# Six of the twelve pieces of the modulation rows: VectorE multiplies and adds the slices of w_ada, TensorE sums over the partitions

**Profile.** One profiled execution on the slowest core, in us unless ns is written; L12 is line 12 of the kernel. 1 busy time (PEld: TensorE's weight loads), 2 busy tenths in 40 slices (PEclk: granted clock), 3 DMA queues, 4 the chain that ended last, 5 costly groups with the idle time before them and its releaser, 6 DMA issues.

```text
span 1863.7 us, 25641 instructions
## 1 busy us (share of the span) xinstructions
PE 1713.2 (92%) x8081; PEld 1386.4 (74%) x8082; DVE 894.3 (48%) x1179; ACT 581.0 (31%) x807; POOL 377.1 (20%) x507
## 2 busy tenths in 40 slices
PE   6899999999997388989846999999999999999997
PEld 2577778898886166767735887888888788888885
DVE  1412115555545555435266585474657763544222
ACT  2511125232222334423130353252436441322110
POOL 0000000111211442241101122232223222221211
PEclk9999999999998688989956999999999999999999
DMA  9553433443533614243234558474757772622111
GB/s 323 196 180 111 152 121 98 112 111 89 121 74 63 203 46 137 79 147 113 79 147 173 194 210 306 135 293 179 279 200 279 288 271 96 227 84 85 56 56 34
DMA packets 140470, 286.39 MB, mean 154 GB/s; under 512 B 13904, under 2 KB 72320, under 8 KB 140416
## 3 DMA queue, kind: packets, MB, share of 16 engines
q1 hardware_dynamic: 109872, 186.02, 30.2%
q0 software_dynamic: 30544, 99.64, 15.7%
HBM read 235.27 MB, written 58.20 MB: 157 GB/s over the span
## 4 chain that ended last, share of the span: by engine, by line
PE 38%; DMA 4%; DVE 4%; issue 3%; DVEq 1%; ACT 0%; POOL 0%; POOLq 0%
PE bank L1422 12%; PE bank L1424 11%; PE bank L1423 11%; PE bank L1417 2%; DMA acc<-out_dram,aidx 2%; DMA out_dram<-acc,sidx 2%; PE bank L1482 1%; DVE wi_l L1282 1%; PE bank L1446 1%; DMA xg<-h_scratch,idx 0%; DVE acc L1591 0%; DVE xT_l L1568 0%; DVE wo_l L1286 0%; DVEq L1270 0%; DVE ysb L1588 0%
## 5 line engine op out<-in xcount | busy, mean ns | idle before, releaser
L1422 PE MATMUL bank<-wi_h,xT_h 128*128 128x512 f32 x752 | 298.6, 397 | 8.4 <-issue 6.7
L1424 PE MATMUL bank<-wi_h,xT_l 128*128 128x512 f32 x752 | 294.6, 392 | 0.0
L1423 PE MATMUL bank<-wi_l,xT_h 128*128 128x512 f32 x752 | 294.5, 392 | 0.0
L345 PE MATMUL bank<-hT_h,w_h 128*128 128x512 f32 x512 | 204.0, 398 | 0.0
L347 PE MATMUL bank<-hT_h,w_l 128*128 128x512 f32 x512 | 199.6, 390 | 0.0
L346 PE MATMUL bank<-hT_l,w_h 128*128 128x512 f32 x512 | 199.6, 390 | 0.0
L1422 PEld LDWEIGHTS bank<-wi_h,xT_h 128*128 128x128 f32 x752 | 142.1, 189 | 37.8 <-issue 9.6
L1424 PEld LDWEIGHTS bank<-wi_h,xT_l 128*128 128x128 f32 x752 | 141.9, 189 | 30.1
L1423 PEld LDWEIGHTS bank<-wi_l,xT_h 128*128 128x128 f32 x752 | 142.2, 189 | 28.3
L1282 DVE TENSOR_TENSOR wi_l<-wi,wi_h 128x1024 fp32r<-128x1024 f32 x128 | 150.4, 1222 | 12.5 <-ACT wi_h L1300 6.0
L1422 PE MATMUL bank<-wo_h,hidT_h 128*128 128x512 f32 x376 | 151.2, 402 | 3.7 <-DVE hidT_l L1574 3.7
(11 more groups left out here) (225 smaller groups left out, 3031.2 us busy)
## 6 DMA issues: line engine op xcount, KB each, us to landing
wi<-in_moe_w_in_dram SPq DMA_DIRECT2D x128, 512.0 KB, 6.3
wo<-in_moe_w_out_dram SPq DMA_DIRECT2D x64, 512.0 KB, 5.4
w1r<-in_conv_w_pw_dram SPq DMA_DIRECT2D x32, 512.0 KB, 4.1
uv<-in_w_ada_dram SPq DMA_DIRECT2D x6, 2048.0 KB, 8.5
ada<-in_w_ada_dram SPq DMA_DIRECT2D x6, 2048.0 KB, 9.2
u_scratch<-u_st POOLq DMA_DIRECT2D x32, 256.0 KB, 2.6
uv<-u_scratch SPq DMA_DIRECT2D x64, 128.0 KB, 4.6
v_scratch<-uv POOLq DMA_DIRECT2D x64, 128.0 KB, 3.8
```

Source lines behind the costliest of these rows:

```text
L345: pe.matmul(ps, a_h, b_h, start=first, stop=False)
L1422: pe.matmul(ps, a_h, b_h, start=first, stop=False)
L1423: pe.matmul(ps, a_h, b_l, start=False, stop=False)
L1424: return pe.matmul(ps, a_l, b_h, start=False, stop=last)
```

**Starting point.**

- time, median of 3 runs: 1867.47 us
- time of the profiled execution: 1866.07 us
- its span: 1863.7 us
- mean granted TensorE clock: 0.95
- TensorE busy, share of the span: 92%
- VectorE busy: 48%
- ScalarE busy: 31%
- GpSimd busy: 20%
- 199 to 243 us: TensorE, VectorE, ScalarE busy: 44.00, 6.53, 6.03 us
- 800 to 850 us: TensorE, VectorE, GpSimd busy: 44.50, 18.69, 23.08 us
- modulation matmuls in all: 192 records, 0.592 us each

**Computes.**

```python
mods = jnp.einsum('bd,lde->lbe', jax.nn.silu(c), w_ada) + b_ada[:, None, :]   # D = 1024, 6 rows of 1024
sh1, sc1, g1, sh2, sc2, g2 = jnp.split(mods[i], 6, axis=-1)
h = modulate(rms_norm(x, norm_mix_g[i]), sh1, sc1)
a, g = jnp.split(h @ w_pw1 + b_pw1, 2, axis=-1)        # pointwise 1, then GLU
u = a * jax.nn.sigmoid(g)
u = depthwise_conv31(u) + b_dw
u = layer_norm(u, ln_g, ln_b)                          # over the channels
y = jax.nn.silu(u) @ w_pw2 + b_pw2
x = x + g1 * y
h = modulate(rms_norm(x, norm_ffn_g[i]), sh2, sc2)
x = x + g2 * grouped_moe(h, ...)
```

**Modification.** In C = 1 to 6, VectorE computes for each partition the sum over k of w_ada[k, partition, :] times silu(c)[k, partition] times D in eight dependent steps, four ahead of the first GLU product of that C and four behind it. TensorE then makes one matmul of `ones_mean` (all elements 1/D) with the 128x512 result, which sums over the partitions. The first six pieces stay as they were. In the back, the eight semaphores for the arrival of the odd v buffers become one, on which GpSimd waits for all eight loads before its first addition.

```diff
--- before.py
+++ after.py
@@ -137,6 +137,8 @@
                 vec_rows = fb("vec_rows", [6 * KD, P])
                 cols = fb("cols", [P, 2 * KD])
                 csil = fb("csil", [P, KD])
+                csil_d = fb("csil_d", [P, KD])
+                part = fb("part", [P, H])
                 small = fb("small", [P, 3, TT])
 
                 uv = uv_flat[:].rearrange("p (r g n) -> p r g n", r=2, g=FP)
@@ -153,6 +155,7 @@
                 vec_full, vec_done, csil_done, csbc_done = fs("vec_full"), fs("vec_done"), fs("csil_done"), fs("csbc_done")
                 ada_in = [fs(f"ada_in{i}") for i in range(2)]
                 mods_full, mods_row = fs("mods_full"), fs("mods_row")
+                part_step = fs("part_step")
                 row_t, cols_done = fs("row_t"), fs("cols_done")
                 ones_done, sel_done = fs("ones_done"), fs("sel_done")
                 rows_in, gain_done = fs("rows_in"), fs("gain_done")
@@ -341,6 +344,12 @@
                         last = pe.matmul(ps[:], csil_bc[:, k, :], ada[n % 2][:, k, :], start=(k == 0), stop=(k == KD - 1))
                     last.then_inc(mods_full, 1)
 
+                def fold_mods(pe, n):
+
+                    pe.wait_ge(part_step, KD * (n - 5))
+                    pe.wait_ge(mods_row, n - 1)
+                    pe.matmul(ps_z[n % 2][:], ones_mean[:], part[:], start=True, stop=True).then_inc(mods_full, 1)
+
                 def product(pe, ps, a_h, a_l, b_h, b_l, first, last):
                     pe.matmul(ps, a_h, b_h, start=first, stop=False)
                     pe.matmul(ps, a_h, b_l, start=False, stop=False)
@@ -407,7 +416,7 @@
                         pointwise1(pe, C, 1, 0, with_x=2 if last_c else None)
                         pointwise1(pe, C, 1, 1, with_x=2 if last_c else None, k0=4)
                         if 1 <= C < KD - 1:
-                            mods(pe, C + 5)
+                            fold_mods(pe, C + 5)
                     for cc in range(KD):
                         C = KD + cc
                         pointwise1(pe, C, 0, 0, with_x=None if cc else 3)
@@ -560,6 +569,17 @@
                     dve.tensor_tensor(mod_rows[j // 2][:, (j % 2) * H:(j % 2 + 1) * H], ps_z[n % 2][:], bada[n % 2][:],
                                       ALU.add).then_inc(mods_row, 1)
 
+                def gemv(dve, n, k0, k1):
+                    for k in range(k0, k1):
+                        if k == 0:
+                            dve.wait_ge(ada_in[n % 2], 32 * (n // 2 + 1))
+                            dve.wait_ge(mods_full, n)
+                            dve.tensor_scalar(part[:], ada[n % 2][:, 0, :], csil_d[:, 0:1], None, ALU.mult).then_inc(part_step, 1)
+                        else:
+                            dve.wait_ge(part_step, KD * (n - 6) + k)
+                            dve.scalar_tensor_tensor(out=part[:], in0=ada[n % 2][:, k, :], scalar=csil_d[:, k:k + 1], in1=part[:],
+                                                     op0=ALU.mult, op1=ALU.add).then_inc(part_step, 1)
+
                 def split_h(dve, b, k):
                     s_t = KD * b + k
                     dve.wait_ge(hf_done, s_t + 1)
@@ -620,6 +640,8 @@
                     dve.tensor_copy(vec[:], ps_t[0][:, 0:6 * KD]).then_inc(vec_done, 1)
                     dve.wait_ge(csil_done, 1)
                     dve.tensor_copy(csil_bc[:], csil[:].unsqueeze(2).to_broadcast([P, KD, P])).then_inc(csbc_done, 1)
+                    dve.tensor_scalar(csil_d[:], csil[:], float(D), None, ALU.mult).then_inc(ones_done, 1)
+                    dve.wait_ge(ones_done, 1)
                     dve.wait_ge(consts, 6)
                     dve.tensor_copy(ones_hl[:], hl_f32).then_inc(ones_done, 1)
                     dve.tensor_reduce(sel[:], ident[:].rearrange("p (a c) -> p c a", c=GC), AX_X, ALU.add).then_inc(sel_done, 1)
@@ -640,7 +662,11 @@
                         split_h(dve, 0, k)
                     for C in range(KD):
                         w1_lo(dve, 2 * C + 2)
+                        if 1 <= C < KD - 1:
+                            gemv(dve, C + 5, 0, 4)
                         glu(dve, 2 * C)
+                        if 1 <= C < KD - 1:
+                            gemv(dve, C + 5, 4, KD)
                         if C == 0:
                             mods_to_row(dve, 4)
                             for k in range(KD):
@@ -733,7 +759,7 @@
                 ss2, r2, m2 = (small[:, i, :] for i in range(3))
                 w2r = ybuf
 
-                v_in = [[bs(f"v_in{r}_{k}") for k in range(KD)] for r in range(2)]
+                v_in = [[bs(f"v_in0_{k}") for k in range(KD)], [bs("v_in1")] * KD]
                 w2_in = [bs(f"w2_in{i}") for i in range(TT)]
                 w2_scaled, w2h_done, w2l_done = bs("w2_scaled"), bs("w2h_done"), bs("w2l_done")
                 vsum_step, qsum_step = bs("vsum_step"), bs("qsum_step")
@@ -795,12 +821,12 @@
 
                     for k in range(1, KD):
                         if k == 1:
-                            pool.wait_ge(v_in[q % 2][0], 16 * (q // 2 + 1))
+                            pool.wait_ge(v_in[q % 2][0], (16 if q % 2 == 0 else 16 * KD) * (q // 2 + 1))
                             if q >= 2:
                                 pool.wait_ge(mean_full, q)
                         else:
                             pool.wait_ge(vsum_step, NSUM * (q - 1) + k - 1)
-                        pool.wait_ge(v_in[q % 2][k], 16 * (q // 2 + 1))
+                        pool.wait_ge(v_in[q % 2][k], (16 if q % 2 == 0 else 16 * KD) * (q // 2 + 1))
                         pool.tensor_tensor(vsum[:], vt[:, q % 2, 0, :] if k == 1 else vsum[:], vt[:, q % 2, k, :],
                                            ALU.add).then_inc(vsum_step, 1)
 
```

**After the run.** Change in run time: -1.8%.

The changed kernel takes 1834.16 us (median of 4 runs, 1830.06 to 1837.03), beside 1867.62 us before (1867.41 to 1868.94). The medians lie 33.5 us apart; the ratio is 0.9819 with a 95% interval of 0.9802 to 0.9836. The profiled execution took 1830.06 us, the fastest of the four, with a span of 1828.3 us against 1863.7.

The account below looks back on a forecast made before the run. The prediction took TensorE, without idle time in the first half of the first convolution loop, as the bound there: 1867.5 less 33.9 for passes plus 5.0 (4.7 arrivals, 0.3 small operations) gives 1838.6 us, range 1831 to 1846.

Parts of the forecast that it names:

- that term: First convolution loop: six pieces for channel blocks 1 to 6 lose 14 of 16 TensorE passes at 0.404 us, removing 33.9 us.
- VectorE would bring no wait: First convolution loop: eight steps a piece, about 6 us, fit VectorE's idle 9.1 and 6.3 us; no new TensorE wait.
- the predicted 4.7 us: Fourth position block: joining eight arrival semaphores delays GpSimd's sum until the last load lands, adding 4.7 us.
- the step that was named: Fourth position block: GpSimd's sum over channel blocks, on the path before its row scale and VectorE's h; 4.7 us later.
- the second position block pays nothing: Second position block: the joined semaphore should cost nothing, its loads landing while GpSimd still scales w_pw2.
- the small new operations: Allowance of 0.3 us added to the time for small operations that the change brings.
- The sum of 1838.6 us: Whole kernel: forecast time, 1867.5 - 33.9 + 5.0 = 1838.6 us.

**Why the time came out as predicted, and where terms were off.**

**The main cause of the 33.5 us: 84 TensorE passes left a loop in which TensorE never waits.** In 199 to 243 us TensorE is busy 44.00 of 44.00 us before and after. Each of the six pieces took 16 passes, the sum over partitions that replaced it takes 2, and the period of a block fell from 28.64 to 22.66 us. From the transposes of the second x to the first depthwise matmul of the last channel block, which holds the loop, it took 501.5 us before and 465.8 after: 35.8 us less. With the passes cut and no VectorE steps at all, that stretch took 465.7 us: the gain in the loop is the passes', wholly.

**The size of that term was 1.9 us too small.** The prediction took 33.9 us off, from 6.46 us for 16 passes (0.404 each), and let 0.4 us a piece stay for the changeover to the products. It had read the 6.46 us from the start of the piece to the recorded start of the next product. That product is recorded to start 0.64 us before its successor (214.50 and 215.14 us), where products normally start 0.227 us apart; put back to that spacing it starts at 214.91. So the 16 passes and the changeover last 6.87 us (208.04 to 214.91), and in the changed kernel 2 passes and the changeover last 0.86 us (213.69 to 214.55, read the same way). The period fell by 5.98 us for 14 passes, which is 0.427 us a pass, and leaves almost nothing for the changeover. The prediction's division had booked time of the passes as changeover. Six times 5.98 is 35.9.

**That VectorE would bring no wait was right.** The prediction said eight steps of at most 0.75 us, about 6 us a piece, in idle time of 9.1 and 6.3 us. They took 0.48 and seven times 0.75 us, and idle times of 6.4 and 3.3 us are left. With every step done twice, the period moved by 0.01 us.

**The joined semaphore cost about the predicted 4.7 us, by the step that was named.** GpSimd's sum for the fourth position block starts with the last of eight loads, 10.8 us after the first issue in place of 5.7. In the kernel before with this edit alone, the stretch from the h (TensorE's input for the router) behind GpSimd's third sum to the h behind its fourth grew by 5.0 us, from 72.25 to 77.23. The whole kernel took 1872.8 us against 1869.5, ratio 1.0021 (1.0011 to 1.0031), which is 3.9 us and can be 2.1 to 5.8. With the eight semaphores put back the change took 1830.0 us against 1834.2, and the stretch 73.4 against 77.1 us. So the joined semaphore gives back about an eighth of the loop's gain.

In the changed kernel TensorE's idle time before that h grew by more, from 5.50 to 13.58 us, while the h itself came only 4.8 us later in its stretch. The other 3.3 us is TensorE having finished its 300 recorded matmuls of the stretch earlier: they took 66.75 us before at a granted clock of 0.91, and 63.47 us at 0.96. The h does not wait for the last of them but for loads, GpSimd and VectorE. Such an idle time must not be read as the price.

**That the second position block pays nothing was right.** From the first mean to the h behind the third sum, where the second block is summed, it took 126.8 us before and 126.2 to 126.7 in the three kernels with the joined semaphore.

**What the sum lacked is the handover to the back stage.** From the first depthwise matmul of the last channel block to the first mean it took 33.4 us before and 29.9 us after. Three parts of it can be read: 16.89 and 16.11 us up to the last eviction of the convolution (granted clock 0.85 and 0.89), 11.45 and 11.05 us from there to the issue of the first v load, and 5.10 and 2.77 us from the issue to the first mean. The last part is most of the difference. The answers for the first v load alone, before and after (SPq is SyncE's queue):

```profile
L757 SPq DMA_DIRECT2D vt<-v_scratch x1: 376/376/376, 608.9 to 608.9; - x1
DMA to landing us min/median/max: 5.1/5.1/5.1
```

```profile
L783 SPq DMA_DIRECT2D vt<-v_scratch x1: 377/377/377, 572.9 to 572.9; - x1
DMA to landing us min/median/max: 2.7/2.7/2.7
```

TensorE's first mean waits for this load:

```profile
PE bank L886 <- DMA vt<-v_scratch: 13.9, 1, 13.9
```

That wait was 16.6 us before. In the kernel before with the joined semaphore alone the load landed after 4.2 us, and the wait was 15.7. In the other three kernels, all with fewer passes, it landed after 2.7 to 2.8 us, and the wait was 14.1 to 14.3. In the two kernels with all passes, the instruction queue moves one packet of 0.02 MB between this issue and the first mean:

```profile
q8 instruction: 1, 0.02, 1.2%
```

In the four kernels with fewer passes, whose programs are shorter (25473 to 25577 recorded instructions against 25641), none falls there. Whether that packet delays the load, no run isolated. So 1.6 to 3.5 us of the gain (against the kernel before with the joined semaphore, and against the kernel before) are located but have no shown cause. The prediction also added 0.3 us for the small new operations; the runs cannot show it, as the start up to the transposes of the second x took 79.0 and 80.2 us in kernels without them and 79.7 to 79.9 us with them.

The account of the profiled execution: +0.9 at the start, -35.8 in the loop, -3.5 at the handover, -0.5 up to the third sum, +4.8 to the fourth, +0.6 to the router, -1.9 to the end, together -35.4 us. It was the fastest of four; the median lies 4.1 us above it. The sum of 1838.6 us was 4.4 us over the measured 1834.2: the passes account for 1.9 us of that and the handover for up to 3.5, and scatter behind the front, which moved the last stage alone between 890.6 and 894.9 us in kernels that share its code, is of the same size.

**What to carry to other kernels.**

Where an engine has no idle time in a stretch, work taken out of its program leaves the span one for one, and work given to an engine whose gaps are longer than it is free; check the gaps before each consumer, not the busy share. Price passes from the period of the loop, and not from the distance to the next recorded start. Look at what a change needs in passing: here the change with a new semaphore also put eight arrivals behind one wait, and a consumer that used to start with the second load now starts with the eighth. Counting the new steps on a semaphore that was already there left the arrivals apart, and took 1830.0 us in place of 1834.2.

**What the runs showed of the hardware.**

- The kernel before scattered from 1865.5 to 1873.1 us over 13 runs of one set, and from 1867.4 to 1868.9 over 4 of another; over six profiled kernels the stages behind the front differ most (from the h behind the fourth sum to the router's slot matmuls 157.0 to 162.2 us, from there to the end 890.6 to 894.9 us), while the loop at a granted clock of 1.00 (the 2.4 GHz level) repeats to 0.2 us.
- In the wait for the v tiles the granted clock falls from 1.00 (2.4 GHz) to 0.50, the 1.2 GHz level. TensorE's last matmul ends at 561.8 us, and the clock is still 1.00 up to 566.8 us. Windows in the changed kernel (window, length, busy TensorE, weight loads, VectorE, ScalarE, GpSimd, granted clock, DMA share, GB/s):

```profile
564.80:566.80 2.00, 0.00 (x0) 0.00 (x0) 0.00 (x0) 0.00 (x0) 1.96 (x4) 1.00 0.87 195
567.40:570.40 3.00, 0.00 (x0) 0.00 (x0) 0.00 (x0) 0.00 (x0) 0.00 (x0) 0.50 0.54 139
```

- TensorE's time for the same work follows the granted clock. The 547 recorded matmuls from the h behind the fourth sum to the next h for which TensorE waits took 120.80 us at 0.92 with the change and separate arrivals, and 116.30 us at 0.95 in the changed kernel; the 120 recorded matmuls of the last channel block took 16.89 us at 0.85 before and 16.11 us at 0.89 after.
- From the h behind the third sum to the h behind the fourth, a slower or faster TensorE changed its own idle time more than the h: in the three kernels with separate arrivals that stretch took 72.3, 73.4 and 73.2 us, though TensorE waited 5.5, 8.6 and 8.4 us in it.
